# The remainder of 14 weight tiles made on GpSimd instead of VectorE, in an eight-core transformer kernel

## The edit

GpSimd, not VectorE, makes `w_lo` for mixing tiles 16, 19, 21, 24 and 26, for tile 1 of the out projection (as before) and for tiles 2, 6, 10, ... 30 of the second MLP half. In GpSimd's program tile 16 stands ahead of the spectral sums, tile 19 ahead of the first of the four sums, tiles 21, 24 and 26 between the second and the third. The sums of squares in the second MLP half are spread between its tiles. VectorE leaves these tiles out.

```diff
--- before.py
+++ after.py
@@ -98,9 +98,6 @@
 STREAM = {name: PLACE[name, 0] for name in ("mix", "out", "mlp_in", "mlp_out", "kq", "pool_in", "value2", "out2", "peer_q")}
 
 
-BY_GPSIMD = STREAM["out"] + 1
-
-
 WHOLE = [*(PLACE["ada", n] for n in range(N_ADA)), *range(STREAM["kq"] + HC, STREAM["value2"]), *range(STREAM["out2"], N_TILES)]
 SPLIT = [j for j in range(N_TILES) if j not in WHOLE]
 
@@ -114,6 +111,9 @@
 def mix_at(s):
 
     return split_at("mix", s)
+
+
+BY_GPSIMD = [*(mix_at(s) for s in (16, 19, 21, 24, 26)), split_at("out", 1), *(split_at("mlp_out", 4 * i + 2) for i in range(DC))]
 
 
 RING_OF = range(RING_SLOTS)
@@ -414,9 +414,9 @@
         return 2 * turn(j) + n + 1
 
     def rest_at(j, n):
-        if j == BY_GPSIMD:
-            return rest_by_gpsimd, n + 1
-        return rest_by_vector, 2 * (turn(j) - (j > BY_GPSIMD)) + n + 1
+        if j in BY_GPSIMD:
+            return rest_by_gpsimd, 2 * BY_GPSIMD.index(j) + n + 1
+        return rest_by_vector, 2 * (turn(j) - sum(i < j for i in BY_GPSIMD)) + n + 1
 
     def used_at(j, n=1):
         return 2 * ON_TENSOR.index(j) + n + 1
@@ -1531,7 +1531,8 @@
 
         def rest_tile(j):
             for n in range(2):
-                rest_half(j, n)
+                if j not in BY_GPSIMD:
+                    rest_half(j, n)
 
         def reciprocal_root(n):
             nc.vector.wait_ge(norm_root, n)
@@ -2116,12 +2117,15 @@
     def gpsimd_program():
         tt = nc.gpsimd.tensor_tensor
 
+        def add_square(n, before, squared, at):
+            nc.gpsimd.wait_ge(squared, at + n + 1)
+            if n > 1:
+                nc.gpsimd.wait_ge(sumsq_added, before + n - 1)
+            tt(sumsq[:, KEPT_COLS], square[:, 0, KEPT_COLS] if n == 1 else sumsq[:, KEPT_COLS], square[:, n % RING, KEPT_COLS], ALU.add).then_inc(sumsq_added, 1)
+
         def add_squares(count, before, squared, at):
             for n in range(1, count):
-                nc.gpsimd.wait_ge(squared, at + n + 1)
-                if n > 1:
-                    nc.gpsimd.wait_ge(sumsq_added, before + n - 1)
-                tt(sumsq[:, KEPT_COLS], square[:, 0, KEPT_COLS] if n == 1 else sumsq[:, KEPT_COLS], square[:, n % RING, KEPT_COLS], ALU.add).then_inc(sumsq_added, 1)
+                add_square(n, before, squared, at)
 
         def rest_tile(j):
             for part in range(2):
@@ -2148,19 +2152,29 @@
             if o:
                 nc.gpsimd.wait_ge(early_loaded, 16 * 5)
             nc.gpsimd.dma_start(kb[0:1, o, 0, :], fbias_d[:, o, :]).then_inc(early_loaded, 16)
+        rest_tile(mix_at(16))
         for i in range(2 * TT):
             f = i % TT
+            if i == 0:
+                rest_tile(mix_at(19))
+            if i == 2:
+                rest_tile(mix_at(21))
+                rest_tile(mix_at(24))
+                rest_tile(mix_at(26))
             nc.gpsimd.wait_ge(spec_products, 2 * i + 1)
             tt(yr[:, f, :], yr[:, f, :], prod[:, f, :], ALU.subtract)
             nc.gpsimd.wait_ge(spec_products, 2 * i + 2)
             tt(yi[:, f, :], yi[:, f, :], gate2[:, f, :], ALU.add).then_inc(spec_multiplied, 1)
-        rest_tile(BY_GPSIMD)
+        rest_tile(split_at("out", 1))
         add_squares(DC - 1, 0, out_squared, 0)
 
         for n in range(FF // P):
             nc.gpsimd.wait_ge(ff_rounded, n + 1)
             tt(ff_lo[:, n, :], square[:, n % RING, KEPT_COLS], ff_hi[:, n, :], ALU.subtract).then_inc(ff_rest, 1)
-        add_squares(DC - 1, DC - 2, out_squared, DC)
+        for i in range(DC):
+            if i >= 2:
+                add_square(i - 1, DC - 2, out_squared, DC)
+            rest_tile(split_at("mlp_out", 4 * i + 2))
         nc.gpsimd.dma_start(poolw[:, :, :], poolw_d).then_inc(att_loaded, 16)
         nc.gpsimd.dma_start(keys[:, :, :], keys_d).then_inc(late_loaded, 16)
         add_squares(RING, 2 * (DC - 2), x_squared2, DC)
```

## What the kernel has to compute

```python
def first_block(x, ...):
    hn = rms_norm(x, norm_mix_pre)
    proj = (hn @ w_in).astype(f32)
    cv = short_conv3(proj[..., :N_CONV], conv_w, conv_b)
    ...                                     # h_m: mLSTM both ways, gated
    z = cv[..., OFF_HV:OFF_HV + H_WIDTH]
    z = cv[..., OFF_HX1:OFF_HX1 + H_WIDTH] * two_sided_fft_conv(z, filt[:, 0, 0], filt[:, 1, 0], fb[0])
    z = cv[..., OFF_HX2:OFF_HX2 + H_WIDTH] * two_sided_fft_conv(z, filt[:, 0, 1], filt[:, 1, 1], fb[1])
    y_h = group_rms(z, H_GROUPS, hyena_norm_w)
    mix = jnp.concatenate([y_m, y_h], axis=-1).astype(x.dtype) @ w_out
    x = x + rms_norm(mix, norm_mix_post)
    hm = rms_norm(x, norm_mlp_pre)
    ff = jnp.square(jax.nn.relu(hm @ w_mlp_in)) @ w_mlp_out
    return x + rms_norm(ff, norm_mlp_post)
```

## Baseline

| | before |
|---|---|
| time, median of 3 runs | 598.08 us (596.22 to 611.29) |
| the profiled execution | 597.19 us, span 595.9 us |
| spans of the 8 cores | 582.9 to 595.9 us |
| TensorE busy | 530.7 us (89%) |
| VectorE busy | 398.8 us (67%) |
| ScalarE busy | 287.7 us (48%) |
| GpSimd busy | 101.2 us (17%) |
| chain of waits, by engine | TensorE 61%, DMA 17%, VectorE 15%, ScalarE 3% |

### Profiler output for the unedited kernel

How to read it: one execution, slowest core, us unless ns; L and a number is a source line. 1 busy time by engine, 2 the same in 40 slices (tenths; PEclk the granted TensorE clock), 3 DMA queues, 4 the chain that set the end, 5 groups by cost and what they waited for, 6 DMA issues and landing times.

```text
span 595.9 us, 8963 instructions; the slowest of 8 cores (582.9 to 595.9 us)
## 1 busy us (share of the span) xinstructions
PE 530.7 (89%) x3359; PEld 398.6 (67%) x3359; DVE 398.8 (67%) x745; ACT 287.7 (48%) x672; POOL 101.2 (17%) x113
## 2 busy tenths in 40 slices
PE   3999898999989898999999999998999957777675
PEld 3876565665756787999999989996956844222221
DVE  2887677556797677799789696887632287443344
ACT  4748322545355454999998654544443123111112
POOL 1000000030031030244232010112200032333210
PEclk9999987999988999999999999999798968555555
DMA  8846943437231089799799899995491829999994
GB/s 212 270 152 194 328 155 125 153 97 279 75 137 37 0 276 352 222 300 322 262 301 299 286 316 343 281 326 216 116 353 53 284 70 318 323 345 335 346 361 168
DMA packets 33626, 139.85 MB, mean 235 GB/s; under 512 B 3877, under 2 KB 4144, under 8 KB 29296
## 3 DMA queue, kind: packets, MB, share of 16 engines
q1 hardware_dynamic: 27648, 100.68, 51.1%
q0 software_dynamic: 5648, 38.26, 19.2%
q10 hardware_dynamic: 288, 0.36, 0.2%
HBM read 139.15 MB, written 0.13 MB: 234 GB/s over the span
## 4 chain that ended last, share of the span: by engine, by line
PE 61%; DMA 17%; DVE 15%; ACT 3%; issue 3%; SPq 1%; DVEq 0%; ACTq 0%
PE psum L548 17%; DMA experts<-in_experts,expert_i 12%; PE psum L547 8%; PE psum L504 6%; PE psum L506 5%; PE psum L505 5%; DMA ring<-in_tiles 3%; PE psum L649 3%; DVE w_lo L1529 2%; PE psum L655 2%; DMA mixT<-in_x 2%; DVE acc L1707 1%; PE psum L1115 1%; PE psum L1008 1%; PE psum L999 1%
## 5 line engine op out<-in xcount | busy, mean ns | idle before, releaser
L1529 DVE TENSOR_TENSOR w_lo<-ring,w_hi 128x512 fp32r<-128x512 f32 x96 | 67.2, 741 | 22.7 <-ACT w_hi L1146 22.2
L504 PE MATMUL psum<-h,w_hi 128*128 128x256 f32 (+1 forms) x256 | 78.6, 307 | 3.3 <-DVE h L1546 1.3
L548 PE MATMUL psum<-ff,w_hi 128*128 128x448 f32 x256 | 81.0, 374 | 0.2 <-DVE w_lo L1529 0.2
L548 PE MATMUL psum<-h,w_hi 128*128 128x448 f32 x256 | 79.8, 375 | 0.0
L505 PE MATMUL psum<-h,w_hi 128*128 128x256 f32 (+1 forms) x256 | 73.6, 287 | 0.0
L506 PE MATMUL psum<-h,w_lo 128*128 128x256 f32 (+1 forms) x256 | 73.6, 287 | 0.0
L2034 DVE CUSTOM_DVE_ANT_0 experts<-experts,psum 128x1024 f32<-128x1024 f32 x32 | 39.0, 1221 | 50.6 <-DMA experts<-in_experts,expert_i 47.4
L547 PE MATMUL psum<-ff,w_lo 128*128 128x224 f32 x248 | 66.5, 268 | 0.2 <-DVE w_lo L1529 0.2
L1146 ACT CAST w_hi<-ring 128x512 fp32r<-128x512 f32 x96 | 55.3, 618 | 19.5 <-DMA ring<-in_tiles 8.1
L1529 DVE TENSOR_TENSOR w_lo<-ahead,w_hi 128x512 fp32r<-128x512 f32 x74 | 49.4, 704 | 17.8 <-ACT w_hi L1146 16.6
L547 PE MATMUL psum<-h,w_lo 128*128 128x224 f32 x224 | 60.2, 269 | 0.1
(11 more groups left out here) (369 smaller groups left out, 996.8 us busy)
## 6 DMA issues: line engine op xcount, KB each, us to landing
ring<-in_tiles SPq DMA_DIRECT2D x71, 512.0 KB, 6.5
ahead<-in_tiles SPq DMA_DIRECT2D x69, 512.0 KB, 6.6
more_ring<-in_tiles SPq DMA_DIRECT2D x48, 512.0 KB, 6.4
const<-in_const POOLq DMA_DIRECT2D x1, 1504.0 KB, 12.7
mixT<-in_x SPq DMA_DIRECT2D x2, 512.0 KB, 9.5
const<-in_const POOLq DMA_DIRECT2D x2, 512.0 KB, 7.7
xT<-in_x_kept SPq DMA_DIRECT2D x1, 896.0 KB, 7.0
ks<-in_filt_w POOLq DMA_DIRECT2D x1, 512.0 KB, 6.5
```

The lines of the kernel that those rows point to most:

```text
L504: mm(out, weight[0], moving[0], start=start, stop=False, skip_group_check=skip)
L548: step = mm(banks[bank][:, 0:2 * KEPT], w[0], both, start=begin, stop=last and c == DC - 1)
L1529: tt(w_lo[:, turn(j) % 2, half(n)], tile_of(j)[:, half(n)], w_hi[:, turn(j) % 2, half(n)], ALU.subtract).then_inc(rest_by_vector, 1)
```

## Timing with the edit

Slower: a run takes 2.1% more time than it did.

| | before | after |
|---|---|---|
| time, median | 597.15 us (4 runs) | 609.9 us (4 runs, 607.55 to 623.49) |
| ratio | | 1.0212, 95% interval 1.0156 to 1.0268 |
| span of the slowest core in the profile | 595.9 us | 608.1 us |
| VectorE busy | 398.8 us, 745 instructions | 402.6 us, 719 instructions |
| GpSimd busy | 101.2 us, 113 instructions | 141.9 us, 139 instructions |

The change is a loss, and the interval lies clear of 1; whether it is over 2% the interval does not settle. VectorE has 26 instructions less (two halves of 13 tiles; the fourteenth, of the out projection, was GpSimd's before) and is busy longer. That is the first thing to see: what is left of its work got slower.

A forecast was written before the change was run, and what follows sets the result against it. It took TensorE to bound the second MLP half and VectorE two places of the mixing stage. Minus 1.3, minus 2.4, plus 1.9 and plus about 0.7 made about 1 us less: 597.0 us, between 592.5 and 602.0.

The forecast's parts named there:

- The second MLP half costs nothing to 1 us: Second MLP half, TensorE-bound: tiles come 1.2 us later but two buffers leave over 2 us; zero to plus 1 us.
- a term of about 0.7: The second MLP half's entry in the forecast's sum: plus about 0.7 us.
- A half-tile takes GpSimd 1.27 us and VectorE 0.69: Price of the 26 moved half-tile subtractions: a tile's remainder takes 2.54 us on GpSimd instead of 1.37.
- The rival: Second MLP half: GpSimd and VectorE hold each other up, eight tiles each delay TensorE 1.2 us; about 607 us, chance 0.03.
- Tile 16: Mixing stage: taking its remainder out of VectorE's unbroken run moves the run's end by 1.29 us, a gain.
- Tile 26: Mixing stage, between the two spectral products: its 2.48 us remainder leaves VectorE, a gain of about 2.4 us.
- Tile 21: Mixing stage: behind the second spectral sum on GpSimd, its first half comes at about 131.2 us, a stall of 1.9 us.
- The mixing stage in sum 1.8 us less: Mixing stage terms together: minus 1.3, minus 2.4, plus 1.9 us, with tiles 19 and 24 falling into slack.

## Review

### Why the prediction was wrong

The forecast was about 1 us less, 597.0 us with a range of 592.5 to 602.0. Measured were 609.9 us, slower by 2.1% (95% interval 1.6 to 2.7%). The main cause of the outcome is the second MLP half, 83.4 us before and 93.2 us after on six of eight cores: GpSimd and VectorE held each other up in SBUF, the memory that holds the tiles, and GpSimd had a sum of squares to do first, which made late a tile that had only 1.6 us to spare. With the eight MLP tiles put back on VectorE the half took 83.3 us again.

- *The second MLP half costs nothing to 1 us, since two buffers leave a tile over 2 us.* This step failed, by 9.8 us against a term of about 0.7. The slack was taken from the buffers and not from the rows of the tile: ScalarE rounds every fourth tile behind the square of the last output, so tile 14 was rounded at about 353.0 us and wanted at 354.59, a slack of 1.6 us. In the kernel before these tiles had about 1.4 to 2.1 us, the next of each four about 2.8 to 3.9. In the 1.6 us had to fit the end of a sum of squares of 1.25 us and a half-tile of 1.27 us that took up to 2.28. With the next tile of each four given to GpSimd instead, the same work on the same engines, the half took 85.8 us. With the sum of squares behind the tile it took 89.2 us.

- *A half-tile takes GpSimd 1.27 us and VectorE 0.69.* GpSimd's price came from the only tile that it had made. In the second MLP half, beside VectorE, its half-tiles had medians of 1.58 to 2.01 us by buffer, and VectorE's remainders took up to 1.80 us. With VectorE's modulation sums cut to one column GpSimd's tiles took 2.55 to 3.0 us instead of up to 4.0, and the half fell from 93.2 to 87.0 us; with the sum of squares moved behind the tile as well it fell to 85.7. What these two left, 2.3 us, stays open: GpSimd's own length or collisions with VectorE's next remainder.

- *The rival: the two engines hold each other up, about 607 us, with a chance of slower of 0.03.* The hold-up is what happened, and it had a row: a VectorE remainder of 2.35 instead of 1.29 us beside GpSimd. It was given eight times 1.2 us, and eight tiles cost 9.8 us; that the two are so near is luck. Its argument, more work of the two engines than the stage has time, is not borne out: with the next tile of four on GpSimd the two did the same work in a stage of 85.8 us. Nor is the 1.2 us, GpSimd's extra length alone, what each tile cost: without the modulation sums and with the sum of squares behind, the eight tiles cost 2.3 us in all. The hold-up acts on when a remainder is ready. How strong it can be showed in the kernel before with sixteen subtractions added on GpSimd that nobody waits for: the half grew from 83.4 to 93.1 us and more, TensorE waiting for VectorE, which was busy for 84.66 us of a window of 95. The chance was far too low for a mechanism with a row of its own.

- *Tile 16, taken out of VectorE's unbroken run of work, gives 1.3 us.* Wrong in sign. VectorE's unbroken run from the last window of the taps to the modulation sums took 15.5 us before (83.42 to 98.90) and 17.0 after (77.61 to 94.58): without the 1.29 us of the remainder, but with 3.10 us instead of 0.42 for a sign change that waited until GpSimd had made the whole tile.

- *Tile 26, on the path between the two spectral products, gives 2.4 us.* Mis-sized. The 2.48 us left VectorE, but two other instructions grew, from 0.42 to 1.33 us beside GpSimd's tile 26 and from 0.47 to 1.43 beside its spectral sum, which had stood beside the remainder before. From the divisions of the second head to the last spectral product VectorE took 10.9 us before (164.09 to 174.96) and 10.3 after (161.58 to 171.91): 0.5 us.

- *Tile 21 costs 1.9 us, since it stands behind a spectral sum.* The wait came, a little shorter: in the changed kernel the chain goes through both halves of that sum and the tile's first half, and TensorE stood idle for 1.4 us in front of it. The chain of waits of the kernel after, in order of time (start, us, what):

```profile
123.28 1.27 POOL cv L2165
124.54 1.23 POOL cv L2167
125.77 1.23 POOL w_lo L2133
...
127.13 0.36 PE psum L504
```

- *The mixing stage in sum 1.8 us less.* Wrong in sign: it took 2.4 us more with the five tiles alone (150.3 to 152.7 us; the stage repeats to about 0.8 us from run to run). With tiles 16 and 21 back on VectorE as well it took 148.7, so these two together are the loss, and no run tells them apart.

Which instructions suffered fits a rule. Those of VectorE that grew beside GpSimd have their operands in SBUF alone; those that read an operand from PSUM, where TensorE's products go, such as the spectral products of 0.68 us and the additions to the outputs of 0.39 us, did not. The Trainium skill's page "SBUF — State Buffer", section "Who interferes with whom", states just this: a VectorE instruction with two SBUF inputs contends with a GpSimd instruction that reads SBUF, tensor_scalar can take the port pair that the two share as well, and the one that comes second "fully blocks". The traces agree on which instructions are held up. They show more than one instruction's wait: the sign change waited through two subtractions of GpSimd, 2.55 us, although its start is recorded 0.27 us ahead of the first. The Trainium skill's "GPSIMD Engine Reference", section "Key points", calls VectorE about twice as fast for elementwise work; here it is 0.69 against 1.27 us for a half-tile alone, and up to 2.28 us beside VectorE.

### What to carry to other kernels

Work moved from VectorE to GpSimd is not off VectorE's path if both read SBUF: price it with rows in which both were at work, and look at what VectorE does in SBUF at that time, since even work that nobody waits for cost about 10 us here, where VectorE kept all its own. Before a slower engine gets a tile, read that tile's own slack from the trace, from its rounding to its first product: tiles of one loop had very different slack, and one tile further the same change cost 2.4 instead of 9.8 us. Put the slower engine's tile ahead of what can wait in its program: that alone gave back 4.0 us. To place it beside VectorE's work on PSUM is what the rows suggest; no run tried it.

### What the runs showed that was not expected

A VectorE instruction of 0.42 us can wait for more than one GpSimd instruction: a sign change took 3.10 us, through two subtractions that followed each other without a gap.

On two cores the second MLP half took 94.8 and 94.9 instead of 93.2 us. On each of the two the mean granted clock was 0.88 of full speed in the stretch from 349.3 to 363.5 us, so for a part of it at the lower level of 1.2 GHz, and on the slowest core products of 0.37 us took 0.60; just ahead TensorE had waited 1.48 and 0.17 us for GpSimd's tile 14. Other cores had waits of the same size (1.49 and 0.17 us on the first) without it, so what sets it off stays open.
